# Differential attention: one quarter of the next gate ahead of the first scores, every other quarter one place earlier

## The chip, the core and the metric

The kernel runs on one core of a Trainium2 chip. The metric is device time in microseconds (us); lower is better. Before the change it is 2515.15 us, the median of three runs.

## What is computed

One inference step of a two-layer backbone on 128 context and 512 latent tokens of width 1024. Each layer normalises its input and modulates it, then one projection of it feeds three attention branches in parallel; each branch is projected back and multiplied by a sigmoid gate that comes from the same projection:

```python
h = rms_norm(x, p['norm_mix']) * (1.0 + scale_m) + shift_m
aq, ak, av, ..., gates = jnp.split(h @ p['w_in'], IN_SPLITS, axis=-1)
s = jnp.einsum('bqmhd,bsmhd->bmhqs', q, k).astype(jnp.float32) * scale
p = jax.nn.softmax(s, axis=-1)
w = (p[:, 0] - lam * p[:, 1]).astype(v.dtype)
oa = jnp.einsum('bhqs,bshe->bqhe', w, v)
g = jax.nn.sigmoid(gates.reshape(b, t, N_BRANCH, D_MODEL))
merged = g[:, :, 0] * (oa @ w_branch_a) + g[:, :, 1] * (ob @ w_branch_b) + g[:, :, 2] * (oc @ w_branch_c)
```

Branch A is the differential attention (two softmaxes per head, four heads), B the latent one, C the grouped one. Context tokens read context keys only; latent tokens read 128 cached keys and the 512 of their own. After the mixers come an output projection and a gated MLP.

## The kernel before, in words

A Python planner (build_plan) writes one list of steps. Each engine walks the same list and emits, in that order, its own instructions of each step, so the order of the list is the order of the queue on every engine: TensorE (PE), VectorE (DVE), ScalarE (ACT), GpSimd (POOL), and SyncE (SP), which issues the weight loads. Engines meet at semaphores alone.

**Weights.** A unit of weights (1 MB in most places) lands in one of two raw slots. A split step halves a unit's half into two terms: ACT copies it rounded into whi (L1840), then DVE subtracts into wlo (L2231). There are two such sub-buffers. prefetch(2), called ahead of every product, adds the splits up to one product beyond the current one, in the list right where it is called.

**Attention A.** The function attention takes a list seq of 18 blocks of scores: 16 of latent queries (128 queries by 640 keys, two softmaxes) and two of context queries, at places 4 and 13. It runs 20 cycles, i = 0 to 19. Cycle i holds, in this order: the scores of block i (score, PE L1671 or L1659; DVE takes the row maximum negmax at L2316, or cmax at L2309), the exponentials (expo, ACT L1973), the transposes of the probabilities of block i-1 (turnp, PE L1685; ACT copies the first part out at L1983, DVE the second at L2369), the product with the values for block i-2 (values, PE L1709), the finishing of block i on DVE (soft, L2349 to L2354), and then parts from the list parts. The next scores wait until both exponentials of this block are done, since they write the same banks.

**Quarters.** In branch A parts holds 16 quarters of gate products: four gates, each in four quarters (quarter_gates; PE L1509, 12 matmuls of 320 columns in each). A quarter is half of the contraction for half of the tokens, all in bank 6; every second quarter is followed by a tanh on ACT (L1958). The first quarter of a gate is where prefetch(2) puts the split of the next gate. A quarter counts as cost 1.8, and a cycle takes one as long as what is done is below its share of the total:

```python
cost = sum(c for c, _ in parts)
cycles, done = len(seq) + 2, 0.0
filled = len(seq) + spread
...
while parts and done < cost * (i + 1) / filled:
    c, part = parts.pop(0)
    part()
    done += c
```

With 16 quarters over 20 cycles the cycles 0 to 3, 5 to 8, 10 to 13 and 15 to 18 take one quarter each; the cycles 4, 9, 14 and 19 take none. So the splits of the gates that follow stand at the ends of the cycles 0, 5, 10 and 15.

**Ahead of it** PE does the last products of the value projection, the transposes of the last two key tiles (turn, L1610), and ACT copies these keys (kA, L1927) and the last values (vA, L1870) to SBUF; the first scores wait for these copies. **Behind it**, at the start of cycle 18, stands ostat, the normalisation of the first two heads: DVE sums squares (L2389), POOL takes the power (L2571), DVE multiplies (L2399). Cycle 19 then has a split and a piece of the modulation product (ada, PE L1344) between values of block 16 and values of block 17.

Of the kernel before, what the change touches and what calls it, by code (L numbers as in the profile page):

```python
# [89 lines left out]
def prob_turns(s):  # L90

    if s["q"] == 0:
        return [[(0, j * P) for j in range(2 if s["br"] == "A" else 4)]]
    every = [(m, k * P) for m in range(1 if s["br"] == "A" else 2) for k in range(NT)]
    return [every[j:j + 4] for j in range(0, len(every), 4)]


def build_plan():
# [9 lines left out]
    def add(kind, **k):  # L108
        plan.append(dict(step=kind, l=at["l"], **k))
# [267 lines left out]
    def attention(br, pairs, fill, hooks={}, left=(), spread=2, ends=()):  # L377

        seq = []
        for i, p in enumerate(pairs):  # L380
            if i % 2:
                seq.append(dict(br=br, p=p - 1, q=0, last=True))
            seq += [dict(br=br, p=p, q=q, last=q == NT - 1) for q in range(1, NT)]
        for i, c in enumerate(seq):
            c.update(n=i, first=i == 0)
        parts = [x for f in fill for x in f()]
# [4 lines that stand above are left out]
        def turn_part(c, j):  # L391
            if 0 <= c < len(seq) and j < len(prob_turns(seq[c])):
                add("turnp", j=j, **seq[c])

        for i in range(cycles):
            for step in hooks.get(i - len(seq), ()):
                if callable(step):
                    step()
                else:
                    add(**step)  # L400
            if i < len(seq):
                add("score", turned=bool(left) and i in (1, 2), **seq[i])
            if i == 0:
                for step in left:
                    step()
            if br == "A" and i < len(seq):
                add("expo", **seq[i])
            turn_part(i - 1, 0)
            if br != "A" and i < len(seq):
                add("expo", **seq[i])  # L410
            turn_part(i - 1, 1)
            if i >= 2:
                now = prob_turns(seq[i - 1]) if i - 1 < len(seq) else []
                add("values", turned_a=int(len(now) > 0), turned_d=int(len(now) > 1), **seq[i - 2])
            turn_part(i - 1, 2)
            if i < len(seq):
                add("soft", **seq[i])
            for _, part in ends[{0: slice(0, 2), 1: slice(2, 3)}.get(i - len(seq) + 1, slice(0))]:
# [5 lines that stand above are left out]
        for _, part in parts:  # L424
            part()
# [63 lines left out]
    def mixers(more):  # L489
# [11 lines left out]
        else:  # L501
# [4 lines left out]
        add("warm")  # L506
        accs([item("av", 512, [], [], None, t) for t in range(NT)], late, (4, 4))
        attention("A", range(NH), [quarter_gates] * 4,
                  {-2: [dict(kind="osq", p=0)], 0: [dict(kind="ostat", p=0)], 1: [split_behind_ada, lambda: ada(False)]})
        add("oturn", p=0)  # L510
# [26 lines left out]
        for half in range(2):  # L537
# [28 lines left out]
            if half:  # L566
                queue_branch(1)
                for c, w in ((CK, 256), (CQ, 512)):
# [3 lines left out]
                queue_branch(2)  # L572
            ends = quarter_gates()
            attention("B", range(2 * half, 2 * half + 2), [ada_steps] * (4 + (3 - half) * more) + [split_steps] * half,
                      spread=-half, ends=ends if half else (),
                      left=[lambda it=it: turn(it, 4) for it in its[-3:]])
# [10 lines left out]
        if more:  # L587
            add("params", of=at["l"] + 1, bank=5)
        finish(cq, 3, chunk(512, False, ck))
        attention("C", range(NH), [quarter_gates] * 4,  # L590
                  {-14: [dict(kind="load_gains", of=at["l"] + 1)], -5: [dict(kind="gains", of=at["l"] + 1)]} if more else {})
        ada_turn()
# [2049 lines left out]
```

## Time and profile before

| what | value |
|---|---|
| three runs | 2515.39, 2515.15, 2514.72 us, median 2515.15 |
| the profiled execution, its own time | 2514.56 us |
| its span, first to last instruction | 2512.7 us |
| PE busy | 2441.7 us (97%) |
| DVE, ACT, POOL busy | 54%, 39%, 17% |
| mean granted TensorE clock | 0.996 |

Rows of a timeline read: start, duration (both us), engine, line, operation, output and inputs with shape, count of merged instructions, and in brackets the idle time just before with what ended it. PE is the matmul itself, PEld the load of its stationary operand. Matmuls overlap, so a new one starts before the record of the last one has ended. In the view of stretches the granted clock is 1.00 at 2.4 GHz and 0.50 at 1.2 GHz.

### The profile page before, as it was taken

To read this page: it belongs to the slowest core of one execution; us is meant where nothing else is said; L and a number is where in the kernel's file an instruction comes from. 1 tells how busy PE (TensorE), PEld (TensorE's weight loads), DVE (VectorE), ACT (ScalarE), POOL (GpSimd) and SP (SyncE) were. 2 spreads that over 40 slices of the span, in tenths; PEclk is the share of its full clock that TensorE was granted. 3 is DMA by queue.
4 is the path that set the end of the run, shared out by engine and by line. 5 is a ranking of instruction groups with operands and counts; after the bars stand their busy time and mean duration, and the time that the engine had idled before them with its cause. 6 is when DMAs were issued, how large, how long until landed. Compare 5 with 4: busy or idle time off the path is not lost. (4 is left out here: it accounts for less than half of the span.)

```text
span 2512.7 us, 42584 instructions
## 1 busy us (share of the span) xinstructions
PE 2441.7 (97%) x16943; PEld 2225.6 (89%) x16943; DVE 1359.4 (54%) x2421; ACT 977.2 (39%) x1724; POOL 415.1 (17%) x350
## 2 busy tenths in 40 slices
PE   8999999999999999999999999999999999999999
PEld 6878976897799999999977799668878999999999
DVE  4675376637665444254456744765476554533452
ACT  5453355424434332133244534453344243322332
POOL 0500022022010221022014001121310112200310
PEclk9999999999999999999999999999999999999999
DMA  8212233322132222222322022322211413222222
GB/s 270 76 35 68 74 118 111 111 82 49 29 123 63 72 79 68 84 67 71 121 85 76 18 86 73 95 86 67 87 35 35 134 51 84 63 76 80 78 64 84
DMA packets 254367, 202.81 MB, mean 81 GB/s; under 512 B 10129, under 2 KB 237443, under 8 KB 254211
## 3 DMA queue, kind: packets, MB, share of 16 engines
q1 hardware_dynamic: 247106, 197.68, 26.2%
q10 hardware_dynamic: 7104, 2.95, 0.4%
q8 instruction: 110, 1.80, 0.3%
q14 instruction: 47, 0.38, 0.1%
HBM read 196.51 MB, written 4.10 MB: 80 GB/s over the span
## 5 line engine op out<-in xcount | busy, mean ns | idle before, releaser
L2231 DVE TENSOR_TENSOR wlo<-raw,whi 128x1024 fp32r<-128x1024 f32 (+4 forms) x284 | 354.4, 1248 | 420.1 <-ACT whi L1840 418.8
L1487 PE MATMUL ps<-hhi,whi 128*128 128x320 f32 x1856 | 423.6, 309 | 2.6 <-DVE scale L2117 1.5
L1840 ACT ACTIVATE whi<-raw 128x1024 fp32r<-128x1024 f32 (+4 forms) x284 | 277.9, 979 | 379.3 <-PE ps L1487 318.4
L1487 PE MATMUL ps<-hlo,whi 128*128 128x320 f32 x1856 | 422.9, 309 | 0.0
L1487 PE MATMUL ps<-hhi,wlo 128*128 128x320 f32 x1856 | 422.7, 309 | 0.0
L1487 PEld LDWEIGHTS ps<-hhi,whi 128*128 128x128 f32 x1856 | 310.0, 188 | 3.7 <-DVE hlo L2425 1.7
L1487 PEld LDWEIGHTS ps<-hlo,whi 128*128 128x128 f32 x1856 | 310.4, 188 | 0.0
L1487 PEld LDWEIGHTS ps<-hhi,wlo 128*128 128x128 f32 x1856 | 310.3, 188 | 0.0
L2560 POOL TENSOR_TENSOR rstd<-smean,mhalf 128x4 f32<-128x4 f32 (+3 forms) x96 | 114.2, 1192 | 524.6 <-DVE smean L2292 523.8
L2587 POOL TENSOR_TENSOR va<-va,vg 128x640 f32<-128x640 f32 x40 | 96.7, 2418 | 594.8 <-DVE va L2493 594.8
L2316 DVE TENSOR_REDUCE negmax<-ps 128x1 f32<-128x640 f32 x192 | 151.1, 820 | 62.3 <-PE ps L1671 61.3
L1509 PE MATMUL ps<-hhi,whi 128*128 128x320 f32 x512 | 176.3, 344 | 1.5 <-issue 1.5
L1973 ACT ACTIVATE prob<-ps,negmax 128x640 f32<-128x640 f32 x192 | 150.5, 791 | 68.3 <-DVE negmax L2316 68.2
L1487 PE MATMUL ps<-ahi,whi 128*128 128x320 f32 x694 | 158.4, 309 | 0.7 <-DVE alo L2508 0.7
L1509 PE MATMUL ps<-hhi,wlo 128*128 128x320 f32 x512 | 158.2, 309 | 0.0
L1487 PE MATMUL ps<-ahi,wlo 128*128 128x320 f32 x694 | 158.1, 309 | 0.0
L1509 PE MATMUL ps<-hlo,whi 128*128 128x320 f32 x512 | 158.1, 309 | 0.0
L1487 PE MATMUL ps<-alo,whi 128*128 128x320 f32 x694 | 158.1, 309 | 0.0
L1983 ACT ACTIVATE probT<-ps 128x512 f32<-128x512 f32 (+1 forms) x172 | 88.2, 513 | 161.0 <-PE ps L1685 161.0
L1472 PE MATMUL ps<-whi,hhi 128*128 128x512 f32 (+2 forms) x400 | 146.4, 366 | 1.1 <-ACT vC L1877 0.9
L1474 PE MATMUL ps<-whi,hlo 128*128 128x512 f32 (+2 forms) x400 | 144.5, 361 | 0.0
L1473 PE MATMUL ps<-wlo,hhi 128*128 128x512 f32 (+2 forms) x400 | 144.0, 360 | 0.0
(264 smaller groups left out, 4265.6 us busy)
## 6 DMA issues: line engine op xcount, KB each, us to landing
raw<-in_w_up SPq DMA_DIRECT2D x88, 512.0 KB, 5.0
raw<-in_w_in SPq DMA_DIRECT2D x40, 1024.0 KB, 5.3
raw<-in_w_ada SPq DMA_DIRECT2D x29, 1024.0 KB, 5.2
raw<-in_w_down SPq DMA_DIRECT2D x16, 768.0 KB, 4.8
raw<-in_w_down SPq DMA_DIRECT2D x16, 640.0 KB, 4.5
adaw<-in_w_ada SPq DMA_DIRECT2D x8, 1024.0 KB, 12.7
raw<-in_w_o SPq DMA_DIRECT2D x8, 1024.0 KB, 6.0
raw<-in_w_branch_a SPq DMA_DIRECT2D x4, 1024.0 KB, 6.2
```

The source lines that it names most:

```text
L1472: pe.matmul(out, hhi[:, kt, c], wh, start=kt == 0, stop=False)
L1473: pe.matmul(out, hhi[:, kt, c], wl, start=False, stop=False)
L1474: mm = pe.matmul(out, hlo[:, kt, c], wh, start=False, stop=kt == KD - 1)
L1487: mm = pe.matmul(out, w[:, sub, c], m[:, kt, o:o + HALF], start=first and i == 0 and a == 0, stop=last and i == len(ks) - 1 and a == 2)
L1509: mm = pe.matmul(bank(6)[:, OFF:], w[:, s["sub"], c], m[:, kt, o:o + HALF], start=kt == a == 0, stop=kt == KD - 1 and a == 2)
L1840: act.activation(dst(whi), src, ACT.Copy).then_inc(S["hi_ready"], 1)
L1973: act.activation(prob[:, slot + m, :], run(m), ACT.Exp, bias=negmax[:, at], accum_out=sums)\
L1983: act.activation(probT[:, s["n"] % 2, 4 * j:4 * j + w, :], bank(4, w * P).rearrange("p (k c) -> p k c", c=P), ACT.Copy)\
L2231: dve.tensor_tensor(dst(wlo), src, dst(whi).bitcast(F32), ALU.subtract).then_inc(S["lo_ready"], 1)
L2316: dve.tensor_reduce(negmax[:, slot + m:slot + m + 1], run(m), AX.X, ALU.max, negate=True)\
L2560: pool.tensor_tensor(rstd[:, par, 0:heads], smean[:, par, 0:heads], mhalf[:, 0:heads], ALU.pow)\
L2587: pool.tensor_tensor(a, a, vg[:, s["s"], :], ALU.mult).then_inc(S["prod_ready"], 1)
```

## The change

In branch A alone, the first element of parts is taken off and emitted ahead of cycle 0. Its cost is not added to done and cost is not worked out anew, so the cycles that take a part stay the same ones; each gets the quarter that the next of them had before, and cycle 18, the last of them, gets none. The splits move with the quarters that call for them.

```diff
@@ -391,6 +391,10 @@
         def turn_part(c, j):
             if 0 <= c < len(seq) and j < len(prob_turns(seq[c])):
                 add("turnp", j=j, **seq[c])
+
+        if br == "A":
+            _, part = parts.pop(0)
+            part()
 
         for i in range(cycles):
             for step in hooks.get(i - len(seq), ()):
```

## Rows read from the trace of the kernel before

**Rows 1.** The page, part 1: busy time, share and instructions of each engine.

```profile
PE 2441.7 (97%) x16943; PEld 2225.6 (89%) x16943; DVE 1359.4 (54%) x2421; ACT 977.2 (39%) x1724; POOL 415.1 (17%) x350
```

**Rows 2.** The timeline of PE, layer 0: last key transposes, scores of blocks 0 and 1.

```profile
120.45 1.03 PE L1610 MATMUL ps<-ident,stage 128*128 128x128 f32 x8
...
122.76 1.35 PE L1671 MATMUL ps<-kA,qA 64*128 64x320 f32 x8 [1.27 <-ACT kA L1927]
...
126.74 1.35 PE L1671 MATMUL ps<-kA,qA 64*128 64x320 f32 x8 [0.68 <-ACT prob L1973]
```

**Rows 3.** The timeline of DVE, the same stretch.

```profile
120.44 1.22 DVE L2231 TENSOR_TENSOR wlo<-raw,whi 128x1024 fp32r<-128x1024 f32 x1
124.11 1.55 DVE L2316 TENSOR_REDUCE negmax<-ps 128x1 f32<-128x640 f32 x2 [2.45 <-PE ps L1671]
...
127.98 1.22 DVE L2231 TENSOR_TENSOR wlo<-raw,whi 128x1024 fp32r<-128x1024 f32 x1
129.12 1.55 DVE L2316 TENSOR_REDUCE negmax<-ps 128x1 f32<-128x640 f32 x2
```

**Rows 4.** The timeline of ACT: the last copy ahead of the exponentials, and a split's whi.

```profile
122.06 0.60 ACT L1870 ACTIVATE vA<-ps 128x512 f32<-128x512 f32 x1
...
126.59 1.05 ACT L1840 ACTIVATE whi<-raw 128x1024 fp32r<-128x1024 f32 x1
```

**Rows 5.** The timeline of PE, layer 0: values and next scores of cycles 3 and 4.

```profile
138.51 1.28 PE L1709 MATMUL ps<-vA,probT 128*128 128x128 f32 x10
141.48 0.71 PE L1659 MATMUL ps<-kA,qA 64*128 64x128 f32 x8
...
142.73 1.28 PE L1709 MATMUL ps<-vA,probT 128*128 128x128 f32 x10
143.94 1.35 PE L1671 MATMUL ps<-kA,qA 64*128 64x320 f32 x8
```

**Rows 6.** The timeline of PE, layer 0: its waits behind the cycles 4, 9 and 14.

```profile
146.47 0.44 PE L1685 MATMUL ps<-ident,prob 128*128 128x128 f32 x2 [1.19 <-DVE prob L2337]
...
167.59 1.35 PE L1671 MATMUL ps<-kA,qA 64*128 64x320 f32 x8 [0.79 <-ACT prob L1973]
...
190.42 1.35 PE L1671 MATMUL ps<-kA,qA 64*128 64x320 f32 x8 [1.12 <-ACT prob L1973]
```

**Rows 7.** The timeline of DVE, layer 0: the first instruction of the cycles 4, 9 and 14.

```profile
142.24 0.69 DVE L2309 TENSOR_REDUCE cmax<-ps 128x4 f32<-128x512 f32 x1 [0.34 <-PE ps L1659]
...
165.02 1.56 DVE L2316 TENSOR_REDUCE negmax<-ps 128x1 f32<-128x640 f32 x2 [0.96 <-PE ps L1671]
...
187.85 1.56 DVE L2316 TENSOR_REDUCE negmax<-ps 128x1 f32<-128x640 f32 x2 [0.65 <-PE ps L1671]
```

**Rows 8.** The timeline of PE, layer 0: scores of block 17, behind the split in cycle 15.

```profile
199.55 1.35 PE L1671 MATMUL ps<-kA,qA 64*128 64x320 f32 x8
```

**Rows 9.** The timelines of PE, POOL and DVE at the end of attention A, layer 0.

```profile
209.21 1.07 PE L1344 MATMUL ps<-raw,cwide 128*32 128x256 f32 x16 [0.68 <-issue]
210.57 1.35 PE L1709 MATMUL ps<-vA,probT 128*128 128x128 f32 x10 [0.30 <-issue]
...
206.72 1.96 POOL L2571 TENSOR_TENSOR orstd<-omean,mhalf 128x10 f32<-128x10 f32 x1 [87.00 <-DVE omean L2393]
...
210.19 0.29 DVE L2369 COPY probT<-ps 128x128 f32<-128x128 f32 x1
```

**Rows 10.** The timeline of PE, layer 1: the first scores of attention A.

```profile
1366.52 1.35 PE L1671 MATMUL ps<-kA,qA 64*128 64x320 f32 x8 [1.27 <-ACT kA L1927]
```

**Rows 11.** Stretches: length, PE, PEld, DVE, ACT, POOL busy, granted clock, DMA.

```profile
432.00:434.00 2.00, 0.48 (x5) 0.23 (x3) 1.33 (x7) 0.69 (x2) 0.72 (x2) 1.00 1.07 361
...
1274.00:1276.00 2.00, 1.09 (x5) 0.94 (x6) 0.31 (x2) 2.00 (x5) 0.00 (x0) 1.00 0.94 286
1276.00:1278.00 2.00, 2.00 (x7) 1.53 (x6) 0.90 (x2) 1.73 (x3) 0.00 (x0) 0.50 0.63 239
1278.00:1280.00 2.00, 2.00 (x7) 1.62 (x6) 1.93 (x5) 0.07 (x1) 0.00 (x0) 0.65 0.00 0
```

## The prediction

> **What bounds the kernel now.** I read the page first: PE is busy for 97% of the span [rows 1], so a gain can only come from the roughly 71 us in which it is not, and a loss from adding to them. Then I read the timeline of PE around attention A for the waits in it, and then DVE's and ACT's for what ends them. Attention A starts with a wait: PE finishes its last transposes at 121.48 us (120.45 + 1.03) and begins the first scores at 122.76, because ACT still copies keys and values out [rows 2]. This wait is what the moved quarter lands in.
>
> Inside attention A there are two kinds of cycle. With a quarter, PE itself sets the pace. Without one (cycles 4, 9 and 14) PE runs dry and waits 1.19, 0.79 and 1.12 us for the softmax chain [rows 6]: scores, row maximum on DVE, two exponentials on ACT, then the next scores. So whatever is late on DVE in a cycle without a quarter makes the kernel longer, and whatever is late in a cycle with one mostly does not: the scores of block 17, behind a cycle whose maximum was held up by a split, show no wait [rows 8]. Layer 1 starts attention A with the same wait to the hundredth [rows 10], and its other cycles repeat, so I work out layer 0 and double it.
>
> **The change, part by part.** A quarter is 12 matmuls. Its time on PE is the gap from values to the next scores with one, 141.48 - 138.51 = 2.97 us, less that without, 143.94 - 142.73 = 1.21 us [rows 5]: 1.76 us.
>
> *First quarter ahead of the scores.* It needs the wlo of gate 0, which DVE finishes at 120.44 + 1.22 = 121.66 us [rows 3], 0.18 after PE is free. It runs to 123.42, so the first scores start 0.66 later than 122.76. The call of prefetch moves along: the split of gate 1 now stands in ACT's and DVE's queues ahead of the first exponentials and the first maximum. ACT is free when vA is out, at 122.66, and takes 1.05 for whi [rows 4], to 123.71. DVE then needs 1.14 from the start of a wlo to the start of the next instruction (127.98 to 129.12 [rows 3]), which frees it at 124.85. The maximum came 1.35 after the start of the scores before (124.11 - 122.76), so PE has scores for it at 123.42 + 1.35 = 124.77; the split costs another 0.08. Term: **+0.74 us** on the scores of block 1. Bounds: 0.66, if the split just fits, and 1.76, if nothing of the quarter is hidden. I take 0.74, since each end is read from a row.
>
> *The split that leaves cycle 0.* Before, it stood between the finishing of block 0 and the maximum of block 1. That maximum began at 129.12; scores at 126.74 and 1.35 behind them make 128.09 [rows 2, 3]. It was 1.03 late, and the next quarter on PE was too short to cover it. Now it is not. Term: **-1.03 us**; bounds -1.03 and 0. I take the first: PE's own work in that cycle ends ahead of it.
>
> *The three other splits.* The first quarters of gates 1, 2 and 3 move from cycles 5, 10 and 15 to 3, 8 and 13, and take along the splits of gates 2, 3 and 4. These now stand on DVE directly ahead of the maxima of cycles 4, 9 and 14, the three that have no quarter. DVE's idle time there is 0.34, 0.96 and 0.65 us [rows 7], a wlo takes 1.14, so 0.80, 0.18 and 0.49 us stick out. The waits of [rows 6] grow by as much. In cycle 4, the context block, it holds up the maximum, the subtraction, the exponentials and the transposes behind them; in 9 and 14 the exponentials and the next scores. Term: **+1.47 us**. Bounds: 0, if DVE takes the split while it waits for ACT, and 3 x 1.14 = 3.42, if the whi comes so late on ACT that none of the idle time serves. The middle is nearest to the rows: DVE's order fixes where the split goes, and ACT has done its copy of probT by then. The cycles 5, 10 and 15 are rid of their splits, but gain nothing, since PE set their pace anyway [rows 8].
>
> *The quarter that leaves cycle 18.* PE has 1.76 us less to do ahead of the last values. But those wait for DVE's copy of probT, and this stands behind ostat: POOL's power from 206.72, DVE's two multiplications behind it, the copy from 210.19, the values at 210.57 [rows 9]. None of this depends on the quarter, so the values come no sooner, and PE waits longer instead: the quarter ended at 209.21 - 0.68 = 208.53 and began at 206.77; without it PE has only ada's 1.07 us of work in the 3.80 us up to 210.57. Term: **0**; bounds -1.76, if the end of DVE's chain is not what the values wait for, and 0.
>
> So thin a stretch may also touch the clock. In layer 1's norm a stretch of 2 us with 1.09 us of PE work was followed by one at a granted clock of 0.50, 1.2 GHz; elsewhere a stretch with 0.48 us of work was not followed by any fall [rows 11]. I take no fall. The Trainium skill (TensorE: Matmul & The Clock Gate, Part 1: The HAM clock gate) says that idleness halves this clock and that sustained work brings it back. By that rule the sum would be the 2520.9 us of the second rival; the rows above follow it in one place and not in the other.
>
> *Queues.* SP's loads follow the splits and are issued earlier, never later: the slots come free sooner. The tanh of each gate moves with its quarter and still runs on ACT while the next scores run. POOL has nothing that is moved past.
>
> **Sum.** 0.74 - 1.03 + 1.47 + 0 = 1.18 us a layer, 2.36 for two. The profiled execution took 2514.56 us (a span of 2512.7 and 1.86 around it), which makes 2516.9; the median of the three runs is 0.59 above that execution, so I forecast 2517.5 us, 0.09% slower. A measurement of this kernel can tell about 0.2%, 5 us, from no change, so this counts as no difference.
>
> **The rivals.**
>
> *The splits are hidden.* The three waits of [rows 6] stay as they are, because DVE does the wlo in time it has. Then only 0.74 - 1.03 is left: -0.58 for two layers, 2514.6 us. For it speaks DVE's idle time in each place [rows 7], against it that it is shorter than 1.14 in all three.
>
> *The clock falls at the end of attention A.* Place: the stretch from 206.77 to 210.57 in each layer, as thin in the new kernel as the one of [rows 11]. Price: 2 us at 0.50 and 2 us at 0.65 lose 1.00 + 0.70 = 1.70 us of a stretch that PE fills (the gate behind it does). Twice 1.70 on top of the sum gives 2520.9 us, slower by 0.23%. It decides from the point where the fall comes in both layers; in one layer alone it is 2519.2 and still no difference. Against it stand ada's work in the middle, the 0.48 us stretch without a fall, and a clock of 1.00 through the waits of attention A up to now.
>
> *The end follows.* If the last values can come 1.76 us earlier in each layer, the sum is 2517.5 - 3.5 = 2514.0 us: the filled wait at the start is then kept as a gain. Against it stands the copy at 210.19, only 0.38 ahead of the values.
>
> That the change does nothing is excluded, since the list is other than before from the first scores on; that the quarter just pushes everything by its 1.76 us gives 2 x 1.02 more, 2519.5 us, within the range.
>
> **How the numbers follow.** Forecast 0.58, hidden splits 0.17, clock 0.15, the end follows 0.10. The range goes from 2514.0, the third rival, to 2521.0, the second, and takes in each bound above taken alone except for the full 3.42 of the splits (2521.4). Chances: slower by over 0.2% needs the clock in both layers or several upper bounds together, 0.12; faster by over 0.2% needs 2.5 us a layer, more than the best bounds of all terms together give (0.66 - 1.03 - 1.76 = -2.13), 0.02 for what I have not seen; within 0.2% is 0.86.
>
> **What would show it.** In the timeline of PE: quarter matmuls (L1509) ahead of the first scores and the wait there down to about 0.2 us; longer waits behind the cycles 4, 9 and 14; a wait near 2.5 us ahead of the last values. In DVE's: wlo directly ahead of cmax in cycle 4, and of negmax in 9 and 14. Wrong would be the sum if the last values of layer 0 began before 210.57 us of the span (I expect about 211.7), and the clock term if a stretch behind them has a granted clock below 1.00.

## The result and the profile after

The changed kernel takes 2520.42 us (median of 14 runs, 2518.36 to 2521.54), the kernel before 2514.81 us beside it (14 runs, 2513.44 to 2517.28). The ratio is 1.0019, with a 95% interval of 1.0012 to 1.0025: slower by about 4.8 us, at the edge of what I called no difference. The forecast was 2517.5. The profiled execution of after took 2518.58 us, for a span of 2516.8.

The page, first part, answers to [rows 1]: the same work in number and nearly in time, so what is added is waiting and a lower clock.

```profile
PE 2442.1 (97%) x16943; PEld 2226.7 (88%) x16943; DVE 1359.5 (54%) x2421; ACT 977.7 (39%) x1724; POOL 415.2 (16%) x350
```

The timeline of PE of the changed kernel, layer 0, the rows that answer to [rows 2, 5, 6, 9]. Lines are 4 higher than before. This execution came to attention A 0.55 us earlier than the one of before (119.90 against 120.45 at the key transposes), so that 0.55 has to be added back in every comparison of starts.

```profile
119.90 1.03 PE L1614 MATMUL ps<-ident,stage 128*128 128x128 f32 x8
121.16 0.42 PE L1513 MATMUL ps<-hhi,whi 128*128 128x320 f32 x1 [0.22 <-DVE wlo L2235]
...
123.11 1.35 PE L1675 MATMUL ps<-kA,qA 64*128 64x320 f32 x8
...
127.12 1.35 PE L1675 MATMUL ps<-kA,qA 64*128 64x320 f32 x8 [0.71 <-ACT prob L1977]
...
131.07 1.35 PE L1675 MATMUL ps<-kA,qA 64*128 64x320 f32 x8
...
144.09 1.35 PE L1675 MATMUL ps<-kA,qA 64*128 64x320 f32 x8 [0.69 <-DVE prob L2316]
146.76 0.69 PE L1689 MATMUL ps<-ident,prob 128*128 128x128 f32 x2 [1.32 <-DVE prob L2341]
147.24 2.34 PE L1713 MATMUL ps<-vA,probT 128*128 128x128 f32 x10
...
169.68 1.35 PE L1675 MATMUL ps<-kA,qA 64*128 64x320 f32 x8 [1.07 <-ACT prob L1977]
...
192.90 1.35 PE L1675 MATMUL ps<-kA,qA 64*128 64x320 f32 x8 [1.51 <-ACT prob L1977]
...
209.16 1.07 PE L1348 MATMUL ps<-raw,cwide 128*32 128x256 f32 x16
213.04 1.35 PE L1713 MATMUL ps<-vA,probT 128*128 128x128 f32 x10 [2.81 <-issue]
```

Two rows of before that are needed beside them: the scores of block 2 with their wait, and the first matmul of a quarter in cycle 3.

```profile
131.68 1.35 PE L1671 MATMUL ps<-kA,qA 64*128 64x320 f32 x8 [1.04 <-ACT prob L1973]
...
139.54 0.39 PE L1509 MATMUL ps<-hhi,whi 128*128 128x320 f32 x1
```

Read it as a list of differences to before, the start added back:

- The quarter stands where the wait of 1.27 was, and the first scores come 0.90 later (123.11 + 0.55 - 122.76), those of block 1 0.93 later.
- The wait ahead of the scores of block 2 (131.68 before) is gone, -0.99.
- Behind cycle 4 the scores now wait 0.69 and the transposes 1.32: together +0.90 (the lag goes from -0.06 at 131.07 to 0.84 at 146.76). Behind the cycles 9 and 14 the waits grew from 0.79 to 1.07 and from 1.12 to 1.51.
- The last values wait 2.81 instead of 0.30: the place of the quarter that left cycle 18 stays empty. The view names no releaser for these two waits (issue); DVE's copy ends 0.11 us ahead of the values (212.65 + 0.28), as it ended 0.09 ahead of them before.
- One of the cycles behind that gives back 0.05.

The sum is 0.93 - 0.99 + 0.90 + 0.28 + 0.39 - 0.05 = 1.46. Read directly, the last values are 213.04 + 0.55 - 210.57 = 3.02 later, of which 1.57 belong to the clock (below): 1.45. Layer 1 has the same 1.44 (3.57 late at its key transposes, 5.01 at its last values). So the order of the work costs about 2.9 us in two layers. I call this the order term.

The timeline of DVE, same kernel, answers to [rows 3, 7, 9]. A wlo now stands ahead of the first negmax and ahead of cmax in cycle 4, and likewise ahead of negmax in the cycles 9 and 14 (at 165.97 and 189.19). At the end DVE still waits for POOL's power, and the copy that the last values need stands behind it, at 212.65.

```profile
123.08 1.23 DVE L2235 TENSOR_TENSOR wlo<-raw,whi 128x1024 fp32r<-128x1024 f32 x1 [1.98 <-ACT whi L1844]
124.48 1.55 DVE L2320 TENSOR_REDUCE negmax<-ps 128x1 f32<-128x640 f32 x2 [0.17 <-PE ps L1675]
...
141.39 1.23 DVE L2235 TENSOR_TENSOR wlo<-raw,whi 128x1024 fp32r<-128x1024 f32 x1
142.53 0.68 DVE L2313 TENSOR_REDUCE cmax<-ps 128x4 f32<-128x512 f32 x1
...
211.18 1.56 DVE L2403 TENSOR_TENSOR merged<-merged,orstd 128x640 f32<-128x640 f32 x2 [2.07 <-POOL orstd L2575]
212.65 0.28 DVE L2373 COPY probT<-ps 128x128 f32<-128x128 f32 x1
```

What the order does not explain is the 2.34 us of the values at 147.24, which take 1.28 in [rows 5]. Stretches of the changed kernel, columns as in [rows 11]:

```profile
144.00:146.00 2.00, 1.35 (x8) 0.78 (x8) 1.40 (x5) 1.09 (x2) 0.00 (x0) 1.00 0.02 4
146.00:148.00 2.00, 1.24 (x6) 1.24 (x7) 1.97 (x4) 0.53 (x1) 0.00 (x0) 0.68 0.00 0
148.00:150.00 2.00, 2.00 (x11) 2.00 (x11) 0.55 (x2) 1.41 (x5) 0.00 (x0) 0.50 0.00 0
150.00:152.00 2.00, 2.00 (x15) 1.73 (x15) 1.49 (x4) 0.32 (x1) 0.00 (x0) 0.97 0.00 0
...
210.00:212.00 2.00, 0.23 (x7) 0.00 (x0) 0.82 (x2) 0.00 (x0) 1.14 (x1) 1.00 0.23 46
212.00:214.00 2.00, 0.96 (x8) 0.99 (x9) 2.00 (x5) 0.00 (x0) 0.00 (x0) 1.00 1.02 353
214.00:216.00 2.00, 2.00 (x18) 1.90 (x17) 1.17 (x4) 1.02 (x2) 0.00 (x0) 1.00 0.74 172
```

Behind the longer waits of cycle 4 the granted clock falls to 0.50 (1.2 GHz). The lag behind before, from the starts as they stand (without the 0.55), grows there from 0.29 to 1.86: 1.57 us for one fall. Behind the empty place at the end (210 to 214) the clock stays at 1.00 in this execution.

The profiled executions differ by 4.1 us of span: -0.55 at the start, 1.45 + 1.57 in layer 0's attention A, 1.1 between (0.87 of it at a fall at 436 to 442 us that this trace of before does not have), 1.44 in layer 1, and the rest, -0.9, behind it, where before has a fall at 1674 to 1680 us (granted clock 0.84, 0.50 and 0.81 in its stretches) and after has none.

### The profile page after: what moved, and what is told of

Same layout as the page of the kernel before. It is cut to its first block and busy times, and to the rows that moved or that the text cites. A ratio compares the mean times of both kernels' runs of the same rounds, so it can differ in the third digit from the quotient of the medians.

```text
span 2516.8 us, 42584 instructions
## 1 busy us (share of the span) xinstructions
PE 2442.1 (97%) x16943; PEld 2226.7 (88%) x16943; DVE 1359.5 (54%) x2421; ACT 977.7 (39%) x1724; POOL 415.2 (16%) x350
```

## The experiments

Two theories stood against each other. By the first the order of the queues alone makes the time. By the second falls of the clock come on top. I first looked for them in cycle 4, where the trace above has one; the first experiments showed them in a second place. The first four kernels undo one part of the change each, or repeat it; every diff is against the changed kernel, with lines left out at "...". Each trace was compared row by row with before, and all terms are relative to the key transposes.

**All splits stay where they were.** Only the quarters move: the first quarter of a gate calls prefetch(1), which adds no split of the gate that follows, and this split is added with the second quarter, in the cycle where it stood before.

```diff
-    def quarter_gates():
+    def quarter_gates(late=False):
...
-            prefetch(2)
+            prefetch(1 if late and i == 0 else 2)
...
-        attention("A", range(NH), [quarter_gates] * 4,
+        attention("A", range(NH), [lambda: quarter_gates(True)] * 4,
```

> The first quarter stands ahead of the first scores as in the change, but all four splits of attention A stay in the cycles where they were before (0, 5, 10, 15). Theory 1 (order of the queues alone): what is left is the first scores about 0.85 us later in each layer, with no gain in cycle 1 and no longer waits in cycles 4, 9 and 14: +1.7 us on the kernel before, about 2516.5 us. Theory 2 (the order of the queues, and a clock that falls in cycle 4 where the moved split makes PE wait longer): the wait of cycle 4 is that of the kernel before, so no fall there and also about 2516.5 us. Rival (the quarter ahead of the scores is itself the whole loss, the splits cost nothing): as slow as the changed kernel, about 2520.4 us.

Measured: 2518.84 us (11 runs), ratio 1.0014 (1.0005 to 1.0023). The trace shows the order term as expected: no gain in cycle 1 and no longer waits behind 4, 9 and 14. The first scores come 0.90 later, as in the changed kernel, so the split ahead of them costs nothing of its own, and 0.91 a layer, 1.8 us in all, lasts to the end. The measured 3.5 us are 1.7 more. The trace has what could make them behind the last values: the clock falls there in both layers (1.5 us each, 3 in all and so more than are needed), and not in cycle 4. Stretches of this kernel, layer 0:

```profile
208.00:210.00 2.00, 0.45 (x11) 0.00 (x0) 0.60 (x1) 0.00 (x0) 1.37 (x1) 1.00 0.13 26
210.00:212.00 2.00, 0.74 (x6) 0.77 (x7) 2.00 (x4) 0.00 (x0) 0.00 (x0) 0.99 0.96 329
212.00:214.00 2.00, 2.00 (x12) 2.00 (x11) 1.39 (x4) 0.00 (x0) 0.00 (x0) 0.50 0.59 188
214.00:216.00 2.00, 2.00 (x12) 2.00 (x11) 0.00 (x0) 1.54 (x3) 0.00 (x0) 0.65 0.99 365
```

**Only the first split moves along**, those of gates 2 to 4 stay.

```diff
+        attention("A", range(NH), [quarter_gates] + [lambda: quarter_gates(True)] * 3,
```

> As the change, but only the split of gate 1 moves ahead of the first scores; the splits of gates 2, 3 and 4 stay in cycles 5, 10 and 15. Theory 1: 0.93 - 0.99 - 0.05 us a layer, -0.2 us in all, about 2514.6 us; the difference to the changed kernel is the three moved splits alone, 1.57 us a layer or 3.1 us. Theory 2: also about 2514.6 us, but then the difference to the changed kernel as it is timed (2520.4 us) is near 5.8 us, since the falls of the clock in cycle 4 go as well. Rival (the quarter is the loss): about 2520.4 us.

Measured: 2516.94 us (11 runs), ratio 1.0008 (0.9999 to 1.0017). In order this kernel is neutral: +0.90 at the first scores, -0.06 from cycle 2 on. Its last values start at the same 210.57 us as before [rows 9] (0.06 sooner, counted from the key transposes), although PE was done with ada 2.8 us ahead of them. The timeline of PE:

```profile
206.70 1.07 PE L1348 MATMUL ps<-raw,cwide 128*32 128x256 f32 x16
210.57 1.35 PE L1713 MATMUL ps<-vA,probT 128*128 128x128 f32 x10 [2.81 <-issue]
```

This settles the step on cycle 18: the quarter that leaves it gives nothing back. In layer 1 the clock falls behind that wait, which cost 1.33 us (the lag goes from 1.04 to 2.37); in layer 0 it does not. Stretches, layer 1:

```profile
1452.00:1454.00 2.00, 0.56 (x12) 0.07 (x4) 0.50 (x1) 0.00 (x0) 1.47 (x1) 1.00 0.14 21
1454.00:1456.00 2.00, 0.63 (x3) 0.66 (x4) 2.00 (x4) 0.00 (x0) 0.00 (x0) 0.75 0.97 303
1456.00:1458.00 2.00, 2.00 (x11) 2.00 (x11) 0.85 (x3) 0.00 (x0) 0.00 (x0) 0.50 0.93 234
```

**Only the three later splits move**, the first stays in cycle 0.

```diff
+        attention("A", range(NH), [lambda: quarter_gates(True)] + [quarter_gates] * 3,
```

> As the change, but the split of gate 1 stays in cycle 0 and only the splits of gates 2, 3 and 4 move (to cycles 3, 8 and 13). Theory 1: 0.85 + 1.57 - 0.05 = 2.4 us a layer, +4.7 us, about 2519.5 us. Theory 2: the same plus a fall of the clock in cycle 4 in at least one layer (1.7 us each), 2521 to 2523 us, with a granted clock of 0.50 shortly behind cycle 4 in the trace. Rival (the splits cost nothing): about 2516.5 us.

Measured: 2523.27 us (7 runs), ratio 1.0031 (1.0020 to 1.0042). The order terms of layer 0 are 0.91 at the first scores, nothing in cycle 1, 0.88 in cycle 4, 0.27 in cycle 9 and 0.39 in cycle 14, with 0.04 that comes back 2.41 in sum; layer 1 has 2.40. So each moved split costs what it costs in the changed kernel, and the first split's move is what earns the 0.99. The time lies above 2515.31 (before, on the same chip) by 8.0 us, though, of which 4.8 are order; the one fall at an end (1462 to 1466 us, 0.60 and 0.55) adds 1.52. The other 1.7 are not in attention A: the trace has falls at 32 to 36, 438 to 442 and 1684 to 1688 us, and no trace of before has the first or both of the others. Why they come together here stays open.

**The changed kernel once more**, for a second trace.

> The changed kernel once more, on the same chip as the other three, for the comparison and for a second trace. Theory 1: the order of the queues gives +2.9 us (1.46 us a layer, read from its first trace), about 2517.7 us, and the rest of the 5.6 us between the medians is chance. Theory 2: again about 2520.4 us, and the trace shows the granted clock at 0.50 behind cycle 4 in layer 0, in layer 1 or in both.

Measured: 2520.07 us (10 runs), ratio 1.0022 (1.0013 to 1.0031). This trace has two falls: behind the end of layer 0 (212 to 218 us; 1.52 us) and behind cycle 4 of layer 1 (1394 to 1398 us; 1.60 us). A third trace of it stands below.

So the terms of the order came out as expected in these kernels, and all their times lay above them: 1.7 us in the first and 1.8 in the second, whose intervals still reach down to the order alone, while those of the last two and of the change itself (3.0 to 6.3 us against 2.9) do not. If the empty place at the end is what lets the clock fall, then filling it must take the falls away. In the next two kernels PE does 12 matmuls there with the weights of the gate that follows, into bank 6, with a result that nobody reads.

**The neutral kernel with its end filled.**

```diff
+            if br == "A" and i == len(seq):
+                add("filler", sub=count["gemm"] % 2)
```

> The kernel with only the first split moved (2516.9 us), and in cycle 18 twelve matmuls of the next gate's weights into bank 6 whose result nobody reads: dead work as long as the quarter that left this place, in time in which PE waits. Theory 1 (order of the queues): nothing changes, 2516.9 us, or more if the dead work is late. Theory 2 (the clock falls behind the thin stretch at the end of attention A): the stretch is as full as in the kernel before, no granted clock below 1.00 from 206 to 220 us and from 1450 to 1470 us of the span, and the time goes back to that of the kernel before, about 2515.3 us, although PE does 3.5 us more work.

Measured: 2514.69 us (11 runs), ratio 0.9997 (0.9988 to 1.0006), against 1.0008 without the filler: with more work for PE, the point estimate is lower by 2.8 us. The timeline of PE shows the 12 matmuls (L1526; first and last), and the last values where they were, to 0.1 us:

```profile
206.38 0.39 PE L1526 MATMUL ps<-hhi,whi 128*128 128x320 f32 x1
...
208.08 0.31 PE L1526 MATMUL ps<-hhi,wlo 128*128 128x320 f32 x1
208.32 1.07 PE L1350 MATMUL ps<-raw,cwide 128*32 128x256 f32 x16
210.43 1.35 PE L1724 MATMUL ps<-vA,probT 128*128 128x128 f32 x10 [1.04 <-issue]
```

Its stretches in layer 1 answer to those of the kernel without the filler:

```profile
1452.00:1454.00 2.00, 2.00 (x23) 1.17 (x22) 0.80 (x2) 0.00 (x0) 1.17 (x1) 1.00 0.00 0
1454.00:1456.00 2.00, 0.95 (x12) 0.96 (x9) 2.00 (x4) 0.00 (x0) 0.00 (x0) 1.00 0.32 72
1456.00:1458.00 2.00, 2.00 (x18) 1.90 (x18) 1.20 (x4) 1.00 (x2) 0.00 (x0) 1.00 1.05 368
```

**The changed kernel with its end filled**, by the same diff.

> The changed kernel (2520.1 to 2520.4 us) with the same dead work in cycle 18 of branch A. Theory 1: 2520.2 us, no change. Theory 2: the falls at the end of attention A go and those in cycle 4 may stay: about 2518.5 us, between the 2.9 us that the order of the queues adds to the kernel before and the changed kernel.

Measured: 2518.26 us (11 runs), ratio 1.0008 (0.9999 to 1.0017), against 1.0019 without the filler, again lower by 2.8 us. The order terms stay (1.40 and 1.41 a layer), and no fall is left at either end; this trace has none in cycle 4 either. What remains over 2516.0, before on this chip, is 2.3 us by the medians, close to the order's 2.8. Either pair alone is within its intervals. Both together give -0.11% with half an interval of about 0.08% (worked out from the four intervals as independent ones), which speaks for a shorter kernel with the end filled. The two kernels with the filler share their runs of before, though, so the four are not quite independent. The executions that were traced do not show the gain: with the filler they took 2516.60 and 2518.56 us, without it 2516.06 (the neutral kernel) and 2518.58 to 2520.28 (the change). In each of the two traces with the filler, and in none of the other eleven behind the first 30 us, a fall elsewhere is about twice as long as the rest: at 1676 to 1684 us in the neutral kernel, at 436 to 443 us in the change. The first, which costs 1.82 us against before and its shorter fall there, has these stretches:

```profile
1676.00:1678.00 2.00, 1.88 (x20) 0.61 (x18) 1.46 (x2) 1.49 (x4) 0.00 (x0) 0.68 0.40 134
1678.00:1680.00 2.00, 1.91 (x4) 1.34 (x5) 1.76 (x5) 0.77 (x2) 0.00 (x0) 0.50 0.45 113
1680.00:1682.00 2.00, 2.00 (x6) 1.20 (x5) 0.82 (x1) 0.00 (x0) 0.00 (x0) 0.50 1.07 377
1682.00:1684.00 2.00, 2.00 (x10) 1.50 (x8) 0.82 (x1) 0.41 (x1) 0.00 (x0) 0.62 0.10 34
```

Whether the filler brings these longer falls, or they came by chance in the two executions that were traced, no run here decides.

**Needed work in the empty place.** If that place is free, it should hold something that PE has to do anyway. Here it takes two quarters of the first half of the gate that follows attention A; ada, which stood between the values of blocks 16 and 17, moves behind the first output transposes, and the second half follows as two quarters where the whole gate was. Only the first split moves along.

```diff
+        more = quarter_gates("own") if br == "A" else []
...
+            if i == len(seq):
+                for _, part in more[:2]:
+                    part()
...
-                  {-2: [dict(kind="osq", p=0)], 0: [dict(kind="ostat", p=0)], 1: [split_behind_ada, lambda: ada(False)]})
+                  {-2: [dict(kind="osq", p=0)], 0: [dict(kind="ostat", p=0)], 1: [split_behind_ada]})
         add("oturn", p=0)
+        ada(False)
         add("osq", p=1)
         add("ostat", p=1)
-        gate()
+        for _, part in rest:
+            part()
```

> The kernel with only the first split moved, and the wait at the end of attention A filled with work that has to be done anyway: the two quarters of the next gate's first half stand in cycle 18, a piece of the modulation product moves behind the first output transposes, and the next gate's second half stays where the whole gate was. The end of DVE's chain stays where it is and the gate behind it is 3.5 us shorter; the second output transposes then wait for DVE, as I read from the rows at 1466 us about 2.4 us earlier than before. Theory 1: 2 x 2.4 us off 2516.9 us, 2512.1 us. Theory 2: 2 x 2.4 us off the kernel before and no falls there, about 2510.3 us. Rival (the end follows the quarters): 2516.9 us or more.

Measured: 2510.40 us (10 runs), ratio 0.9977 (0.9967 to 0.9986): faster than both kernels. The timeline of PE, layer 0: the last values wait 0.29 again, and the second output transposes, at 222.14 us before, start at 219.44.

```profile
209.69 1.35 PE L1722 MATMUL ps<-vA,probT 128*128 128x128 f32 x10 [0.29 <-issue]
210.88 1.25 PE L1745 MATMUL ps<-ident,merged 128*128 128x128 f32 x10
...
218.44 1.07 PE L1357 MATMUL ps<-raw,cwide 128*32 128x256 f32 x16 [0.96 <-DMA raw<-in_w_ada]
219.44 1.31 PE L1745 MATMUL ps<-ident,merged 128*128 128x128 f32 x10
```

Relative to the key transposes (0.84 early here) that is -1.86, in layer 1 -1.65: 3.5 us by order, where 2.4 a layer was expected; that the time came out near the expected 2510.3 us is therefore in part luck. The measured 5.6 are more, but the interval (3.5 to 8.3 us) reaches down to it; in the trace the rest lies outside attention A, where this kernel has fewer falls (none at 432 to 442 or at 1672 to 1684 us). That part I do not count as earned.

**The quarter taken from another cycle.** The first scores still get a quarter ahead of them, but the place that is given up is cycle 7, where PE sets the pace, instead of 18; the other splits stay in the cycles 5, 10 and 15.

```diff
-        attention("A", range(NH), [quarter_gates] * 4,
+        attention("A", range(NH), [quarter_gates, lambda: quarter_gates(True), quarter_gates, quarter_gates],
...
+                if br == "A" and i == 7:
+                    done += QUARTER
+                    break
```

> The first quarter and the first split ahead as in the change, but the place given up is cycle 7, where PE sets the pace, and not cycle 18; the other splits stay in cycles 5, 10 and 15. Theory 1: cycle 7 falls from 4.90 to 3.95 us, 0.95 us a layer, 1.9 us off the kernel before, 2513.4 us. Theory 2: the same, unless PE's new wait in cycle 7 makes the clock fall there: then 1.3 to 1.7 us of it comes back for each fall. Rival (a quarter costs its 1.76 us wherever it stands): as before, 2515.3 us.

Measured: 2512.11 us (11 runs), ratio 0.9985 (0.9976 to 0.9994): faster. The timeline of PE, end of cycle 7: the quarter of 1.76 us is gone and a wait of 0.75 stands in its place, for the exponentials.

```profile
155.41 1.28 PE L1716 MATMUL ps<-vA,probT 128*128 128x128 f32 x10
...
157.44 1.35 PE L1678 MATMUL ps<-kA,qA 64*128 64x320 f32 x8 [0.75 <-ACT prob L1980]
```

The scores of block 8 come 0.95 earlier for it, and 0.87 of that lasts. The change's cycle 18 gives nothing, so that is the difference of the two places, and the end keeps its work (the last values wait 0.29). With the -0.07 of the cycles before it, the order gives -0.95 a layer, 1.9 us as expected; the measured 3.9 us have an interval from 1.5 to 6.0, and what makes the other 2.0, if they are real, stays open.

**Two more traces of before, and a third of the changed kernel.** One timed execution each, against one of before of 2515.79 us.

> The kernel before, unchanged, for a second trace. Theory 2: no granted clock below 1.00 within attention A or at its end in either layer (122 to 220 us and 1366 to 1465 us), since its place in cycle 18 is filled and its wait of cycle 4 is the shorter one. Theory 1 says nothing on the clock; falls in the same places here would speak against theory 2.

> The kernel before a third time, with the same expectation: no fall of the clock within attention A or at its end.

> The changed kernel once more, for a third trace. Theory 2: at least one fall of the clock within attention A or at its end, in the stretches behind cycle 4 or behind the last values. Theory 1 says nothing on the clock: no fall here, at a time near 2520 us, would speak against theory 2.

Measured: 2514.89, 2513.72 and 2520.28 us. The two of before have no fall in attention A or at its end. The third trace of the changed kernel has two, at the places of the second one. Its stretches:

```profile
210.00:212.00 2.00, 0.00 (x0) 0.00 (x0) 1.06 (x2) 0.00 (x0) 0.90 (x1) 1.00 0.36 80
212.00:214.00 2.00, 1.20 (x9) 1.23 (x10) 2.00 (x4) 0.00 (x0) 0.00 (x0) 0.89 1.05 366
214.00:216.00 2.00, 2.00 (x11) 2.00 (x11) 0.94 (x3) 0.30 (x1) 0.00 (x0) 0.50 0.70 161
...
1394.00:1396.00 2.00, 1.43 (x7) 1.43 (x8) 1.95 (x4) 0.72 (x2) 0.00 (x0) 0.64 0.00 0
1396.00:1398.00 2.00, 2.00 (x11) 2.00 (x11) 0.57 (x1) 1.22 (x5) 0.00 (x0) 0.51 0.00 0
```

Counted over all thirteen traces, two layers each:

| place | traces | falls |
|---|---|---|
| end of attention A, empty | change x3, splits stay, first split, last splits | 6 of 12 |
| end of attention A, with a quarter, the filler or the next gate | before x3, both fillers, next gate, from cycle 7 | 0 of 14 |
| cycle 4, with a split ahead of cmax | change x3, last splits, change with filler | 3 of 10 |
| cycle 4, without | before x3, splits stay, first split, its filler, next gate, from cycle 7 | 0 of 16 |

## Why the prediction was right, and where it failed

The forecast, no difference, held by its own bound, and the time is within the range; but 2520.42 is nearer to the second rival's 2520.9 than to the 2517.5 that I took. That it held is in part luck: the ratio's interval reaches past 0.2%, and one more fall a run, 1.5 us, would have taken the ratio itself there. Step by step:

- **First quarter ahead of the scores: right, undersized.** I had 0.74, of which 0.66 for the quarter; the runs show 0.90 in all of them. The quarter takes 1.95 us from its first matmul to the scores behind it (121.16 to 123.11), not the 1.76 that I worked out from [rows 5]; before it has the same in the quarter of cycle 3 (139.54 to 141.48, 1.94). The gap without a quarter that I took off, 1.21, was too long: a quarter follows the values after 1.03 (138.51 to 139.54). By the same error I had the quarter of cycle 18 begin at 206.77; it began at 206.52. The further 0.08 for the split was not due: DVE even waits 0.17 for the scores, and without that split the term is the same.
- **The split that leaves cycle 0: right**, -0.99 for -1.03. Where it stays (all splits stay, last splits), the gain is absent.
- **The three other splits: right**, 0.90, 0.28 and 0.39 for 0.80, 0.18 and 0.49, together 1.57 for 1.47. The rival that they are hidden falls: without their move these waits are as before. In cycle 4 most of it comes a step earlier than I had put it, ahead of the scores of block 5 (0.69), which wait for the subtraction out of their bank.
- **The quarter that leaves cycle 18: right as to order.** The end does not follow, as the 210.57 us of the neutral kernel shows; the third rival falls.
- **The sum** is therefore 1.45 a layer instead of 1.18: 2.9 us, not 2.4.
- **"I take no fall": this step failed.** I had the place at the end, the price (1.70; measured 1.33 and 1.52) and the row that spoke for it [rows 11], and gave it 0.15, because of one thin stretch without a fall and a clock of 1.00 through the waits of before. Both grounds were weak. In the third trace of before, the stretch of 432 to 434 us that I had held against it is followed by a fall too (433 to 437 us). And a clock of 1.00 through the waits of before said nothing of a longer one: at the empty end it fell in half of the layers. My sign for it, a clock below 1.00 behind the last values, is absent from the first trace of the change and there in the second and third. The rival's condition, a fall in both layers there, came in one trace of six. And I had not seen the second place at all, cycle 4, where the wait in front of the scores adds to the one behind them (1.57, 1.60 and 1.59 us). The change's three traces have 1, 2 and 2 falls, 2.6 us a run on average; with the order this gives 5.5 us, for 5.6 between the medians and 4.8 (3.0 to 6.3) by the ratio. The three spans of each kernel differ by 5.1 us in the mean, so the falls elsewhere nearly cancel.

What stays open: in which executions and which layer the clock falls. The clock of the changed kernel fell behind cycle 4 in layer 0 once and in layer 1 twice, and every one of the six traces with an empty end has a fall in one of the two places at least. No run separates the two places from each other in the change: a kernel with the end filled and the splits moved showed none in cycle 4, but that is one trace. And the filler's effect on the falls elsewhere is not known.

## What to carry over

A place where an engine's work is hidden behind another engine's chain is free in both directions: taking work out of it gains nothing, so take it from a cycle which that engine paces, or put needed work in (here a ratio to before of 0.9977, against 1.0008 for the kernel with the same splits and the place empty). Look up what travels with the step that is moved: the splits that the quarters call for cost 1.57 us a layer where three of them landed ahead of a row maximum, and earned 0.99 where one left it. And spare work on a busy engine may hold up its clock (no fall at the 14 ends with work in the place, 6 at the 12 without): before an idle stretch is made longer, price a fall behind it.

## What the runs showed of the hardware

I had not expected that a kernel can be no slower, and by its medians is faster, for dead work: 12 matmuls a layer whose result nobody reads, a ratio to before of 1.0008 without and 0.9997 with them, and in layer 1 a granted clock behind the last values of 1.00 instead of 0.50. Nor that falls at the same place of the same code come and go between executions: the work at 432 to 442 us has one in one trace of before and none in the other two, that at 1674 to 1680 us in two of the three. The Trainium skill (TensorE: Matmul & The Clock Gate, Part 1: The HAM clock gate) says that the gate watches activity in windows which do not start with the kernel, so that the same kernel can meet them differently in each run. The traces agree that it varies, with a fall at the end of layer 0 in two of the three traces of the changed kernel and none in the first, but no run here shows the windows themselves.
